# Input projections and modulation rows in plain fp32 matmuls in place of three fp32r products of split halves, with deeper weight rings

**Profile.** One profiled execution on the slowest core, in us unless ns is written; L12 is line 12 of the kernel. 1 busy time (PEld: TensorE's weight loads), 2 busy tenths in 40 slices (PEclk: granted clock), 3 DMA queues, 4 the chain that ended last, 5 costly groups with the idle time before them and its releaser, 6 DMA issues. The chain is left out here.

```text
span 1552.4 us, 14884 instructions; the slowest of 8 cores (1532.9 to 1552.4 us)
## 1 busy us (share of the span) xinstructions
PE 1028.2 (66%) x4666; PEld 752.9 (48%) x4666; DVE 958.6 (62%) x1051; ACT 412.8 (27%) x479; POOL 562.6 (36%) x309
## 2 busy tenths in 40 slices
PE   2678898989989899798889998889780000000004
PEld 0244487767768778687678876664340000000000
DVE  4586757276845333665544522745679988677786
ACT  5555441333321325334331212343420000000001
POOL 3435404333423233121200002700056768677650
PEclk9689999999999999899999997989895555555555
DMA  9877666699875673565555655589989999999994
GB/s 286 262 237 220 205 217 201 200 283 311 280 248 202 228 232 113 197 187 177 182 198 171 217 195 167 189 289 338 328 258 339 343 333 340 335 341 338 337 337 174
DMA packets 91446, 389.51 MB, mean 251 GB/s; under 512 B 9480, under 2 KB 28744, under 8 KB 55976
## 3 DMA queue, kind: packets, MB, share of 16 engines
q1 hardware_dynamic: 53864, 211.82, 41.5%
q0 software_dynamic: 18432, 134.23, 25.4%
q10 hardware_dynamic: 19072, 42.51, 8.3%
HBM read 369.61 MB, written 18.92 MB: 250 GB/s over the span
## 5 line engine op out<-in xcount | busy, mean ns | idle before, releaser
L1708 PE MATMUL p_rows<-x_own,twice_identity 64*64 64x512 f32 x8 | 7.8, 1080 | 356.4 <-DVE h L1864 356.4
L418 POOL TENSOR_TENSOR light_parts<-arena,light_parts 128x1024 fp32r<-128x1024 f32 x48 | 127.3, 2652 | 281.2 <-ACT light_parts L480 281.2
L1565 POOL DMA_INDIRECT ring<-in_u,expert x64 | 122.1, 1907 | 170.8 <-DVE expert L1813 134.4
L1708 PEld LDWEIGHTS p_rows<-x_own,twice_identity 64*64 64x64 f32 x8 | 1.1, 202 | 361.9 <-issue 361.9
L612 DVE SCALAR_TENSOR_TENSOR arena<-arena,c_act 128x512 f32<-128x512 f32 x135 | 151.1, 1119 | 17.4 <-DMA arena<-in_w_ada 4.1
L1565 POOL DMA_INDIRECT ring<-in_v,expert x64 | 139.0, 2172 | 58.4 <-DVE mod_gate L1864 23.8
L154 PE MATMUL p_proj_bank<-h_hi,win_hi 128*128 128x512 f32 x384 | 157.7, 411 | 0.9 <-PEq L302 0.7
L1820 DVE SCALAR_TENSOR_TENSOR mod_scale<-ring,h 128x2048 f32<-128x2048 f32 x64 | 146.7, 2292 | 18.6 <-DMA ring<-in_u,expert 12.8
L155 PE MATMUL p_proj_bank<-h_lo,win_hi 128*128 128x512 f32 x384 | 153.9, 401 | 0.0
L171 PE MATMUL p_proj_bank<-win_hi,h_hi 128*128 128x512 f32 x384 | 153.2, 399 | 0.0
L156 PE MATMUL p_proj_bank<-h_hi,win_lo 128*128 128x512 f32 x384 | 152.3, 397 | 0.0
(11 more groups left out here) (286 smaller groups left out, 2170.6 us busy)
## 6 DMA issues: line engine op xcount, KB each, us to landing
arena<-in_w_ada SPq DMA_DIRECT2D x52, 1024.0 KB, 7.7
win_stage<-in_w_in SPq DMA_DIRECT2D x38, 1024.0 KB, 9.4
mod_half<-in_w_ada SPq DMA_DIRECT2D x56, 512.0 KB, 4.7
arena<-in_w_in ACTq DMA_DIRECT2D x48, 512.0 KB, 7.0
win_stage<-in_w_ada SPq DMA_DIRECT2D x16, 1024.0 KB, 7.5
ring<-in_w_out SPq DMA_DIRECT2D x16, 1024.0 KB, 11.2
ring<-in_w_query SPq DMA_DIRECT2D x16, 1024.0 KB, 21.0
x_all<-in_x SPq DMA_DIRECT2D x4, 1024.0 KB, 19.4
```

Source lines behind the costliest of these rows:

```text
L418: nc.gpsimd.tensor_tensor(l_lo, light[:, l % LIGHT_STAGES], l_hi.bitcast(F32), ALU.subtract).then_inc(z["l_lo"], 1)
L1565: nc.gpsimd.indirect_dma_start(ring[row_place(n)][:], None, dram[table], bass.IndirectOffsetOnAxis(expert[:, pick:pick + 1], 0)).then_inc( ...
```

**Old kernel.**

- time, median of 3 (lowest to highest): 1558.54 us (1553.93 to 1560.72)
- span of the profiled execution, slowest core: 1552.4 us
- spans of the 8 cores: 1532.9 to 1552.4 us
- busy: TensorE, VectorE, ScalarE, GpSimd: 1028.2, 958.6, 412.8, 562.6 us
- first and last heavy matmul start: 101.1 and 943.15 us
- TensorE busy, granted clock and traffic, 500 to 600 us: 94.41 us, 0.97, 206 GB/s
- the same, 800 to 900 us: 95.08 us, 0.98, 203 GB/s
- the same, 1250 to 1350 us: 0.00 us, 0.50, 337 GB/s

**Computes.**

```python
c_act = silu(c)[:, None, :]
cc_act = silu(c_ctx)[None, None, :]
sh1, sc1, g1, sh2, sc2, g2 = split(c_act @ w_ada + b_ada, 6)      # w_ada: 2048 x 12288
csh1, csc1, ... = split(cc_act @ w_ada + b_ada, 6)
h = rmsnorm(x, norm1_g) * (1.0 + sc1) + sh1                       # x: 512 x 2048
hc = rmsnorm(ctx, norm1_g) * (1.0 + csc1) + csh1                  # ctx: 256 x 2048
parts = split(h @ w_in, IN_SPLITS)                                # w_in: 2048 x 8192
cparts = split(hc @ w_in, IN_SPLITS)
```

**Patch.** All activations are kept once, as `h` in float32, and every projection and modulation product is one plain float32 matmul that reads the landed weights directly. The copies and subtractions that made the halves are gone from ScalarE, VectorE and GpSimd. The freed room holds more weight buffers: heavy 6 (was 4 in the opening and 2 after it), light 6 (was 3), `mod2` 3 and then 4 half units (was 2). A buffer is loaded again once TensorE has multiplied it; SyncE issues the light loads.

```diff
-LIGHT_STAGES = 3
+LIGHT_STAGES = 6
...
-STAGES = 4
-assert len(OPENING) % STAGES == 0
+STAGES = 6
+MOD2_STAGES = 3
+HALF_STAGES = 4
+AHEAD = 3
...
-def feature_tile(nc, k, hi, lo, bank, u, c, part):
+def feature_tile(nc, k, w, bank, u, c, part):
 
     mm = nc.tensor.matmul
     for t in range(4):
-        kt, w = 4 * u + t, slice(t * 512 + c * P, t * 512 + (c + 1) * P)
+        kt, cols = 4 * u + t, slice(t * 512 + c * P, t * 512 + (c + 1) * P)
         first, final = kt == 0, kt == KT - 1
         if part == "f_min":
 
-            tok = lambda h: h[:, kt, :].rearrange("p (a n) -> p a n", a=3)[:, 0:3:2, :]
+            tok = k.h[:, kt, :].rearrange("p (a n) -> p a n", a=3)[:, 0:3:2, :]
             dst = bank[c][:].rearrange("p (a n) -> p a n", a=2)
         else:
-            tok = lambda h: h[:, kt, 0:SEQ]
+            tok = k.h[:, kt, 0:SEQ]
             dst = bank[c][:]
-        mm(dst, hi[:, w], tok(k.h_hi), start=first, stop=False)
-        mm(dst, hi[:, w], tok(k.h_lo), start=False, stop=False)
-        last = mm(dst, lo[:, w], tok(k.h_hi), start=False, stop=final)
+        last = mm(dst, w[:, cols], tok, start=first, stop=final)
         if part != "f_min":
 
             dst = bank[4 + c // 2][:, c % 2 * CTX:(c % 2 + 1) * CTX]
-            mm(dst, hi[:, w], k.h_hi[:, kt, SEQ:TOK], start=first and c % 2 == 0, stop=False, skip_group_check=True)
-            mm(dst, hi[:, w], k.h_lo[:, kt, SEQ:TOK], start=False, stop=False, skip_group_check=True)
-            last = mm(dst, lo[:, w], k.h_hi[:, kt, SEQ:TOK], start=False, stop=final, skip_group_check=True)
+            last = mm(dst, w[:, cols], k.h[:, kt, SEQ:TOK], start=first and c % 2 == 0, stop=final, skip_group_check=True)
     return last
...
-def token_tile(nc, k, hi, lo, bank, u, c):
-    mm = nc.tensor.matmul
+def token_tile(nc, k, w, bank, u, c):
     for t in range(4):
-        kt, w, tok = 4 * u + t, slice(t * 512, (t + 1) * 512), slice(c * P, (c + 1) * P)
-        mm(bank[c][:], k.h_hi[:, kt, tok], hi[:, w], start=kt == 0, stop=False)
-        mm(bank[c][:], k.h_lo[:, kt, tok], hi[:, w], start=False, stop=False)
-        last = mm(bank[c][:], k.h_hi[:, kt, tok], lo[:, w], start=False, stop=kt == KT - 1)
+        kt = 4 * u + t
+        last = nc.tensor.matmul(bank[c][:], k.h[:, kt, c * P:(c + 1) * P], w[:, t * 512:(t + 1) * 512], start=kt == 0, stop=kt == KT - 1)
     return last
...
-def load_heavy(sp, k, dram, s):
-    sp.dma_start(k.stage[s % 2][:], dram["w_in"][s // 4, :, s % 4 * UNIT:(s % 4 + 1) * UNIT]).then_inc(k.stage_in[s % 2], 16)
+def load_stage(sp, k, dram, i):
+    if i < len(OPENING):
+        kind, n = OPENING[i]
+    else:
+        kind, n = "heavy", i - len(OPENING) + 4
+    src = dram["w_in" if kind == "heavy" else "w_ada"][n // 4, :, n % 4 * UNIT:(n % 4 + 1) * UNIT]
+    sp.dma_start(k.stage[i % STAGES][:], src).then_inc(k.stage_in[i % STAGES], 16)
+def wait_stage(eng, k, i):
+    eng.wait_ge(k.stage_in[i % STAGES], 16 * (i // STAGES) + 16)
...
-        stage = k.stage + [take(UNIT) for s in range(2, STAGES)]
-        stage_in = k.stage_in + [sem(f"win_in{s}") for s in range(2, STAGES)]
-        own = sb("h_own_parts", [P, KT, 2 * OWN], F32R)
-        light = take(LIGHT_STAGES, LIGHT)
-        l_parts = sb("light_parts", [P, 2, LIGHT], F32R)
-        l_hi, l_lo = l_parts[:, 0], l_parts[:, 1]
-        w_hi, w_lo = (w + [t[:].rearrange("p a n -> p (a n)")] for w, t in ((k.w_hi, own), (k.w_lo, l_parts)))
-        acc, bias = take(2, 512), sb("mod2_bias", [1, 2, 512])
+        plan, kz, out, bank, stage = k.plan, k.z, k.out, k.bank, k.stage
+        light = sb("light", [P, LIGHT_STAGES, LIGHT])
+        ada = [sb(f"mod2_stage{s}", [P, UNIT]) for s in range(MOD2_STAGES)]
...
+            for s in range(4, slots + AHEAD):
+                i = place(s)
+                wait_multiplied(sp, i - STAGES)
+                load_stage(sp, k, dram, i)
+                for l in LIGHTS.get(s - AHEAD + 1, ()):
+                    load_light(l)
+                for a in MOD2_UNITS.get(s - AHEAD + 1, ()):
+                    load_mod2(a)
...
-            for i in MOD1_PLACES:
-                b = parts_at(i)
-                pool.wait_ge(kz["hi"], i + 1)
-                wait_multiplied(pool, i - 3)
-                nc.gpsimd.tensor_tensor(w_lo[b][:, CUT:], stage[i % STAGES][:, CUT:], w_hi[b][:, CUT:].bitcast(F32), ALU.subtract).then_inc(z["mod_lo"], 1)
-            for l in range(8 * LIGHT_GROUPS):
-                pool.wait_ge(z["l_hi"], l + 1)
-                if l >= 1:
-                    pool.wait_ge(z["l_used"], l)
-                nc.gpsimd.tensor_tensor(l_lo, light[:, l % LIGHT_STAGES], l_hi.bitcast(F32), ALU.subtract).then_inc(z["l_lo"], 1)
...
-            def high(i):
-                act.wait_ge(stage_in[i % STAGES], 16 * (i // STAGES) + 16)
-                wait_multiplied(act, i - 3)
-                a(w_hi[parts_at(i)][:], stage[i % STAGES][:], ACT.Copy).then_inc(kz["hi"], 1)
...
-            def split(i):
-                b, cols = parts_at(i), slice(0, CUT if i in MOD1_PLACES else UNIT)
-                dve.wait_ge(kz["hi"], i + 1)
-                wait_multiplied(dve, i - 3)
-                v.tensor_tensor(w_lo[b][:, cols], stage[i % STAGES][:, cols], w_hi[b][:, cols].bitcast(F32), ALU.subtract).then_inc(kz["lo"], 1)
...
-                    wait_read(pe, i)
-                    hi, lo = w_hi[parts_at(i)], w_lo[parts_at(i)]
+                    wait_stage(pe, k, i)
                     for t in range(4):
 
-                        kt, cols = 4 * u + t, slice(t * 512, (t + 1) * 512)
-                        mm(sums_of[0:4, :], parts[:, kt], hi[:, cols], start=kt == 0, stop=False)
-                        product = mm(sums_of[0:4, :], parts[:, kt], lo[:, cols], start=False, stop=kt == KT - 1)
+                        kt = 4 * u + t
+                        product = mm(sums_of[0:2, :], k.c_act[:, kt], stage[i % STAGES][:, t * 512:(t + 1) * 512], start=kt == 0, stop=kt == KT - 1)
...
-                pe.wait_ge(z["l_lo"], l + 1)
+                pe.wait_ge(s_l[l % LIGHT_STAGES], 16 * (l // LIGHT_STAGES) + 16)
                 if l == 0:
-                    pe.wait_ge(z["own"], 2)
                     pe.wait_ge(z["mod"], MOD1_CHUNKS)
                 if l % 8 == 0:
                     plan.wait_free(pe, kz, l // 8, "own")
                 for t in range(2):
-                    kt, w = 2 * (l % 8) + t, slice(t * 512, (t + 1) * 512)
-                    mm(p_own[:], own[:, kt], l_hi[:, w], start=kt == 0, stop=False)
-                    product = mm(p_own[:], own[:, kt], l_lo[:, w], start=False, stop=kt == KT - 1)
+                    kt = 2 * (l % 8) + t
+                    product = mm(p_own, k.h[:, kt, 0:OWN], light[:, l % LIGHT_STAGES, t * 512:(t + 1) * 512], start=kt == 0, stop=kt == KT - 1)
...
-            def heavy_lo(s):
-                S = FIRST_STAGE + s
-                dve.wait_ge(kz["hi"], place(S) + 1)
-                plan.wait_used(dve, kz, S - 2)
-                v.tensor_tensor(w_lo[S % 2][:], k.stage[S % 2][:], w_hi[S % 2][:].bitcast(F32), ALU.subtract).then_inc(kz["lo"], 1)
...
-            k.h_hi = sb("h_hi", [P, KT, TOK], F32R, c1)
-            h_lo_place = nc.sbuf_base
-            k.h_lo = sb("h_lo", [P, KT, TOK], F32R, c1)
-            k.x = nc.alloc_sbuf_tensor_at("x_all", [P, KT, TOK], F32, offset=h_lo_place)
+            k.h = sb("h", [P, KT, TOK], F32, c1)
 
             k.out, k.out_stored = [sb(f"proj_out{s}", [P, 512], F32, c1) for s in range(OUTS)], [k.semaphore(nc, f"proj_stored{s}") for s in range(OUTS)]
-            k.stage, k.stage_in = [sb(f"win_stage{s}", [P, UNIT], F32, c1) for s in range(2)], [k.semaphore(nc, f"win_in{s}", passing=True) for s in range(2)]
-            k.w_hi, k.w_lo = ([sb(f"win_{n}{s}", [P, UNIT], F32R, c1) for s in range(2)] for n in ("hi", "lo"))
+            k.stage, k.stage_in = [sb(f"win_stage{s}", [P, UNIT], F32, c1) for s in range(STAGES)], [k.semaphore(nc, f"win_in{s}", passing=True) for s in range(STAGES)]
```

More of the change, by code:

```diff
@@ L319, in modulation_and_input_projection @@
-        pair_sum = sb("pair_sum", [4, 2])
+        csig, craw = sb("c_sig", [P, KT, 2]), sb("c_raw", [P, KT, 2])
         mod, gain = sb("mod1", [P, ADA1, 2]), sb("gain1", [P, KT, 2])
-        x = lambda t, a, b: k.x[:, t, a:b]
+        x = lambda t, a, b: k.h[:, t, a:b]
         square = lambda t: light[:, t % 2, 0:TOK]
         sums = acc[:].rearrange("p a n -> p (a n)")[:, 0:TOK]
-        row = lambda c: out[c % 2][0:4, :]
+        row = lambda c: out[c % 2][0:2, :]
         p_row = [pb(f"p_mod_row{s}") for s in range(2)]
-        p_own, p_mod = p_row
+        p_own, p_mod = p_row[0][0:OWN, :], p_row[1]
@@ L328, in modulation_and_input_projection @@
         ss_lat, ss_ctx = bank[0], bank[1]
-        names = ("small small_too c_sig c_act c_hi c_parts ones sq sqd ss ln rstd mod_lo mod_used row col mod gain g h_hi h_lo "
-                 "own l_hi l_lo l_used acc mod_sum")
```

(153 more changed lines are left out.)

52 lines of the change are left out of this document (10 added, 42 removed).

**Effect.** Slower: a run takes 12.3% more time than it did.

The changed kernel took 1747.47 us in the median (1744.24 us the fastest) against 1556.24 us before on the same chip, a ratio of 1.1225 with the interval 1.119 to 1.126: some 190 us slower. The direction was as forecast, the size was not, and the time lies outside the stated range of 1672 to 1726 us.

What follows compares the result with a forecast made beforehand. The prediction took TensorE to bound the projections: 1558 us before, plus 247 of dearer products, less 105 back from waits, clock and smaller gaps, gives 1700 us. Range 1672 to 1726 us; slower 0.95.

Steps and rivals of the forecast that it cites:

- TensorE bounds the projections, and a plain product costs two records, 0.88 us: From 101 to 943 us TensorE is 0.9 busy; a plain product takes about 0.88 us, 0.20 dearer than the split one.
- The sum of +247 us: Added TensorE work in the projections: heavy products about +180 us, 96 light products +40, modulation rows after 101 us +27.
- the term for the 256-column products: In the heavy projections, 256 products of 256 columns cost half the extra of 512 columns: 256 x 0.10 us.
- The strongest other side: A plain product costs one record of 0.44 us, TensorE's work shrinks over 200 us, kernel about 1400; faster given 0.03.
- About 105 us come back: In the projections, ended waits for split halves, a kept high clock and smaller gaps return about 105 us.
- 49 us of waits and 30 of clock: TensorE's split-half waits: 29 us for light_parts, about 20 at modulation rows and mod2 sums; some 30 lost to half clock.
- smaller gaps: Shorter gaps on TensorE, added to the waits and clock to reach about 105 us back; no size of their own.
- A TensorE that never starves keeps the high clock.: Stalls for split halves were each followed by half clock, some 30 us lost in all; without starving the clock stays high.
- Deeper rings have little to give: DMA moves about 200 GB/s in the projections against 340 later, so more weight buffers bring little; no time given.
- The other engines were not the limit: ScalarE, VectorE and GpSimd lose the splitting work, but they did not limit the kernel; no time given.
- The first heavy unit stays near 100 us: Squares, scaling and modulation rows still precede the first heavy unit, so it starts near 100 us; stages after projections only shift.

**Why the direction was right and the size wrong.**

The main cause of the slowdown is the price of a plain fp32 product on TensorE, which sets the pace of the projections. One plain product of 512 columns takes 0.883 us from start to start; the three matmuls of the type fp32r that it replaces took 0.68 (0.227 each). Over 512 products of 512 columns alone (0.202 us dearer each) and 256 pairs of 512 and 256 columns (0.245 us dearer each) this is 166 us, for the 96 light products another 45 (0.93 against 0.46 us), for the modulation rows after the first projection about 28. That is 239 us of new TensorE work. Two runs tested the heavy products alone: each plain product was turned back into three fp32r matmuls in the new structure, with no halves made, so that the projections were left out as a result. The kernel then took 1606.5 us in place of 1745.2, and with the old order of loads as well, 1562.7 in place of 1694.0. So 131 to 139 us of the time hang on the form of the heavy products. The 73 us of the light products and the modulation rows are read from rows; no run put these back.

Point by point:

- **TensorE bounds the projections, and a plain product costs two records, 0.88 us.** Right. It was read from plain products elsewhere in the kernel, and the trace after shows 0.883. The sum of +247 us was 239 by the rows after. Most of the difference is the term for the 256-column products, put at 26 us and measured at about 11 (a pair costs 0.245 us more, a product of 512 columns alone 0.202).
- **The strongest other side, one record per plain product and about 1400 us.** It did not come: 768 products left 1536 records.
- **About 105 us come back because TensorE no longer waits for split halves and keeps the high clock.** Right in size, but not in the kernel as changed. With the order of SyncE's loads in the stage of the recurrence states put back, the projections took 983 us against 842 before, +141, so 239 - 141 = 98 us had come back. The rows show both parts: TensorE's idle time in the projections went from 70 to 7 us, and its granted clock from 0.96 to 1.00. The forecast named 49 us of waits and 30 of clock, and put the other 26 down to smaller gaps without a row. That this kernel took 1694.0 us, beside a forecast of 1700, is in part luck: the sum was 8 us too high, what came back was put 7 us too high, and the two cancel.
- **"A TensorE that never starves keeps the high clock."** This is the step that failed: the forecast put new waits of TensorE at nothing. TensorE starves in a new place, in the stage where the recurrence states are worked out between the units. It waited 34.8 us in four heads for the head's input, which the kernel before had always loaded in time, and ran at a lower granted clock around these waits (0.86 from 800 to 900 us, where it was 0.98 before). Putting the order of SyncE's queue back removed the waits and took the time from 1745.2 to 1694.0 us. These 51 us are the miss. Some 8 of them may not be the order's: with the same order and the same waits, but shallower rings, the kernel took 1736.7 us, and its granted clock was 1.00 from 100 to 700 us, where the changed kernel shows 0.95 to 1.00 with TensorE never idle.
- **Why it was missed.** The diff moved the loads of the gates and of the `mod2` halves ahead by one unit or more. The forecast looked at the sizes of the rings and not at what the issuing queue waits for on the way: a load that is asked for earlier waits longer for its buffer, and the queue is one line. The input had a single buffer and had to be loaded between two fixed points of TensorE's work, some 22 us apart. One such load was issued 16.5 us late, and the loads landed in 13.4 us in the median, against 5.1 with the order put back. With only the gate loads put back the kernel took 1711.1 us, 34 of the 51 us less; putting the `mod2` loads back too gave the other 17.
- **Deeper rings have little to give.** Right. With 4, 3 and 2 buffers in place of 6, 6 and 3 the kernel took 1736.7 us against 1745.2, with intervals that overlap.
- **The other engines were not the limit.** Right for the kernel as changed: VectorE, ScalarE and GpSimd lost 654 us of busy time together, and what showed of it is the 98 us above, in which TensorE had waited for them or run slower. In the run that had both the three fp32r matmuls and the old order it was not so: TensorE waited 23 us for ScalarE to empty a PSUM bank, and ScalarE in turn for its output buffers to be stored.
- **The first heavy unit stays near 100 us, and the stages behind only shift.** Right: it starts at 92 us in place of 101, and from the last projection to the end it is 606 us in place of 609. With the order of loads put back it was 617.

**What to carry to other kernels.**

Price a change of number format on the engine that bounds the stage, from start-to-start distances of the same form elsewhere in the trace: 654 us of work taken off three other engines gave back only the 98 us that TensorE had lost behind them, and 0.2 us more on each of 768 products cost over 130 us. When a diff deepens a prefetch, write down for every load of the shared queue which wait now stands in front of it, and look first at loads with a single buffer. Loads that need only the slack they have should stand behind those with a narrow window.

**What was not expected of the hardware.**

In the profiled execution of the changed kernel the granted clock dips with TensorE busy and no wait before it. The stretches (TensorE, its weight loads, VectorE, ScalarE, GpSimd busy us and instructions, then granted clock, DMA share and GB/s):

```profile
190.00:200.00 10.00, 10.00 (x34) 4.66 (x33) 0.03 (x1) 0.59 (x1) 0.00 (x0) 1.00 0.91 268
...
210.00:220.00 10.00, 10.00 (x29) 5.66 (x28) 5.26 (x7) 0.00 (x0) 0.00 (x0) 0.88 1.00 333
...
240.00:250.00 10.00, 10.00 (x29) 4.97 (x29) 0.00 (x0) 0.86 (x2) 0.00 (x0) 1.00 0.32 105
```

The matmuls themselves stretch, as the timeline of TensorE shows:

```profile
203.77 1.02 PE L143 MATMUL p_proj_bank<-h,win_stage 128*128 128x512 f32 x2
204.62 0.59 PE L147 MATMUL p_proj_bank<-h,win_stage 128*128 128x256 f32 x2
...
208.16 1.23 PE L143 MATMUL p_proj_bank<-h,win_stage 128*128 128x512 f32 x2
209.21 0.70 PE L147 MATMUL p_proj_bank<-h,win_stage 128*128 128x256 f32 x2
```

From start to start the first takes 0.85 us and then 1.05, a factor of 0.81: neither half speed nor full. All eight cores show 0.96 or 0.97 over 190 to 400 us, which is 6 to 8 us. The changed kernel with its old order of loads, and the one with shallower rings, show 1.00 in the 100 us stretches from 200 to 400 us with nearly the same matmuls. In the kernel with only the gate loads put back, cores 2 and 3 show 0.81 from 100 to 250 us and the six others 1.00. Core 3 and then core 0 of the same die:

```profile
100.00:150.00 50.00, 50.00 (x117) 17.45 (x117) 4.83 (x11) 4.88 (x9) 0.00 (x0) 0.81 0.51 143
...
100.00:150.00 50.00, 50.00 (x142) 18.78 (x141) 4.82 (x11) 5.47 (x10) 0.00 (x0) 1.00 0.59 188
```

What sets it off was not tried.

The Trainium skill, "TensorE: Matmul & The Clock Gate", section "Seeing it yourself", tells of a peak-current limit that takes a die to 13/16 of the clock, 0.8125, when three or more of its cores run dense matmuls. The ratio of 0.81 agrees with that. The page also has it take the whole die and last as long as the load does, and these traces show otherwise: the clock is back at 1.00 with TensorE busy throughout, and two cores of a die were at 0.81 while the other two were at 1.00.
